# Sharing the column scaling of the token tiles between VectorE and GpSimd in a hybrid decoder layer

## The diff under test

VectorE scales columns 0 to 767 of tiles 1 to 8 in its one instruction. GpSimd does columns 768 to 1023 in two products: by the norm weights right behind x_power of the tile, and, at the place of x_scale in its own order, by the power, broadcast along the row. The transpose waits for both engines. Tile 0 stays with VectorE.

```diff
+X_OWN = 768
...
+        x_nm = sem("x_nm")
+        x_np = sem("x_np")
... GpSimd
                     elif step == "x_power":
                         eng.wait_ge(x_ms, a + 1)
                         power(a, rs, ms, META if a == 0 else P).then_inc(x_rs, 1)
+                        if a > 0:
+
+                            if a == 1:
+                                eng.wait_ge(norm_in, 16)
+                            eng.wait_ge(x_sq, a + 1)
+                            eng.tensor_tensor(x_buf[a][:, X_OWN:D], x_buf[a][:, X_OWN:D], norm_row[:, X_OWN:D], ALU.mult).then_inc(x_nm, 1)
+                    elif step == "x_scale" and a > 0:
+                        eng.wait_ge(x_nm, a)
+                        eng.wait_ge(x_rs, a + 1)
+                        eng.tensor_tensor(x_buf[a][:, X_OWN:D], x_buf[a][:, X_OWN:D], rs[:, a:a + 1].to_broadcast([P, D - X_OWN]), ALU.mult).then_inc(x_np, 1)
... VectorE, x_scale
-                        eng.scalar_tensor_tensor(x_buf[a][0:n, 0:D], x_buf[a][0:n, 0:D], rs[0:n, a:a + 1], norm_row[0:n, :], ALU.mult, ALU.mult).then_inc(x_n, 1)
+                        own_cols = D if a == 0 else X_OWN
+                        eng.scalar_tensor_tensor(x_buf[a][0:n, 0:own_cols], x_buf[a][0:n, 0:own_cols], rs[0:n, a:a + 1], norm_row[0:n, 0:own_cols], ALU.mult, ALU.mult).then_inc(x_n, 1)
... TensorE, x_turn
                         eng.wait_ge(x_n, a + 1)
+                        if a > 0:
+                            eng.wait_ge(x_np, a)
```

## What the kernel has to compute

```python
def rmsnorm(x, w):
    xf = x.astype(jnp.float32)
    y = xf * lax.rsqrt(jnp.mean(xf * xf, axis=-1, keepdims=True) + NORM_EPS)
    return (y * w.astype(jnp.float32)).astype(x.dtype)

h = jnp.concatenate([meta, x], axis=1)            # 16 + 1024 rows of 1024
u = rmsnorm(h, norm_w[layer])
proj = jnp.einsum('bld,de->ble', u, w_in[layer])  # all branches read u
...
h = h + jnp.einsum('ble,ed->bld', y, w_out[layer])
return rmsnorm(h, final_norm_w)[:, N_META:]
```

## Where the time went without the edit

| | |
|---|---|
| median of 3 runs | 1040.9 us (1040.41 to 1040.98) |
| profiled execution, its own time | 1040.4 us |
| span of its trace | 1038.7 us |
| mean granted clock of TensorE, share of full | 0.991 |
| TensorE matmuls busy (share of span) | 1010.6 us (97%) |
| VectorE busy | 623.7 us (60%) |
| ScalarE busy | 443.3 us (43%) |
| GpSimd busy | 253.9 us (24%) |

### Profiler output for the unedited kernel

How to read it: one execution, slowest core, us unless ns; L and a number is a source line. 1 busy time by engine, 2 the same in 40 slices (tenths; PEclk the granted TensorE clock), 3 DMA queues, 4 the chain that set the end, 5 groups by cost and what they waited for, 6 DMA issues and landing times.

```text
span 1038.7 us, 16326 instructions
## 1 busy us (share of the span) xinstructions
PE 1010.6 (97%) x6177; PEld 923.9 (89%) x6177; DVE 623.7 (60%) x1199; ACT 443.3 (43%) x1020; POOL 253.9 (24%) x222
## 2 busy tenths in 40 slices
PE   3999999999999999999999999999999999999996
PEld 3889999998999999989999999899999898888885
DVE  7545766446257664462576644625766546798866
ACT  6324434343444343434343344343433443644555
POOL 3012341333223413332224133322241330000002
PEclk8999999999999999999999999999999999999999
DMA  8012222221142232211422322114223203994313
GB/s 271 1 44 81 100 67 88 73 62 44 43 139 97 66 90 75 62 42 41 143 89 72 91 75 62 41 41 142 86 71 93 77 30 106 369 377 142 93 51 162
DMA packets 105945, 101.22 MB, mean 97 GB/s; under 512 B 6022, under 2 KB 79852, under 8 KB 105868
## 3 DMA queue, kind: packets, MB, share of 16 engines
q1 hardware_dynamic: 105868, 100.18, 30.0%
HBM read 79.11 MB, written 21.05 MB: 96 GB/s over the span
## 4 chain that ended last, share of the span: by engine, by line
PE 93%; DVE 3%; issue 1%; ACT 1%; DMA 1%; POOL 0%; POOLq 0%; SPq 0%; DVEq 0%; ACTq 0%
PE ps L1601 51%; PE ps L1610 13%; PE ps L1802 9%; PE ps L1586 5%; PE ps L1767 3%; PE ps L1816 2%; PE ps L1745 2%; PE ps L1746 2%; PE ps L1818 1%; PE ps L1822 1%; PE ps L1693 1%; PE ps L1768 1%; PE ps L1787 1%; DMA conv_u<-in_norm_w 1%; PE ps L1749 0%
## 5 line engine op out<-in xcount | busy, mean ns | idle before, releaser
L1601 PE MATMUL ps<-u_hi,w_hi 128*128 128x348 f32 (+3 forms) x1024 | 364.7, 356 | 0.0
L1601 PE MATMUL ps<-u_lo,w_hi 128*128 128x348 f32 (+3 forms) x1024 | 348.4, 340 | 0.0
L1601 PE MATMUL ps<-u_hi,w_lo 128*128 128x348 f32 (+3 forms) x1024 | 347.7, 340 | 0.0
L908 POOL TENSOR_TENSOR w_lo<-w_raw,w_hi 128x1024 fp32r<-128x1024 f32 (+1 forms) x56 | 123.0, 2196 | 344.6 <-ACT w_hi L998 273.1
L1601 PEld LDWEIGHTS ps<-u_hi,w_hi 128*128 128x128 f32 x1024 | 194.3, 190 | 11.4
L1601 PEld LDWEIGHTS ps<-u_hi,w_lo 128*128 128x128 f32 x1024 | 193.5, 189 | 11.0
L1601 PEld LDWEIGHTS ps<-u_lo,w_hi 128*128 128x128 f32 x1024 | 194.0, 189 | 10.3
L899 POOL TENSOR_TENSOR small<-small,m_half 128x1 f32<-128x1 f32 (+2 forms) x57 | 41.6, 731 | 333.7 <-DVE small L1547 144.8
L1382 DVE TENSOR_REDUCE small<-ps 128x1 f32<-128x144 f32 (+7 forms) x64 | 49.6, 774 | 96.0 <-PE ps L1749 95.5
L1802 PE MATMUL ps<-w_hi,u_hi 128*128 128x256 f32 x256 | 73.1, 286 | 0.0
L1802 PE MATMUL ps<-w_lo,u_hi 128*128 128x256 f32 x256 | 71.9, 281 | 0.0
(11 more groups left out here) (302 smaller groups left out, 1743.2 us busy)
## 6 DMA issues: line engine op xcount, KB each, us to landing
w_raw<-in_w_in SPq DMA_DIRECT2D x56, 512.0 KB, 4.1
acum_b<-acum_scratch SPq DMA_DIRECT2D x32, 256.0 KB, 4.3
acum_b<-in_w_out SPq DMA_DIRECT2D x22, 256.0 KB, 4.3
work<-in_w_out SPq DMA_DIRECT2D x16, 256.0 KB, 4.0
t_scratch<-work SPq DMA_DIRECT2D x16, 256.0 KB, 2.2
t_scratch<-acum_b SPq DMA_DIRECT2D x16, 256.0 KB, 2.6
y_scratch<-ys SPq DMA_DIRECT2D x8, 512.0 KB, 4.0
work<-in_x SPq DMA_DIRECT2D x4, 1024.0 KB, 8.5
```

The source lines that it names most:

```text
L908: eng.tensor_tensor(w_lo[:, a % 2, ks, :], w_raw[:, a % 2, ks, :], w_hi[:, a % 2, ks, :].bitcast(F32), ALU.subtract).then_inc(w_lo_ok, 1)
L1601: ins = eng.matmul(dst, w[:, k, 0:m], u[:, k, cols], start=(k == 0 and n == 0), stop=(k == KD - 1 and n == 2))
```

## Measured

New time over old: 1.0020, so close to no change.

The changed kernel takes 1042.44 us, the median of 20 runs (1041.65 to 1044.45), against 1040.44 us for the kernel before (20 runs, 1039.77 to 1041.66). The ratio is 1.0020, 95% interval 1.0014 to 1.0026: 2.0 us slower. The profiled execution took 1042.96 us, its span is 1041.2 us.

The account below looks back on a forecast made before the run. The prediction took the early chain through VectorE's scalings of tiles 1 and 5 to tile 5's transpose as the bound. Up to 0.9 us gained against interference and GpSimd's order summed to 0.5 us lost: 1041.4 us, 8 in 10 within 1040.2 to 1042.6.

Parts of the forecast that it names:

- The place: First 36 us: what counts is when tile 5's transpose starts (23.64 us before); later scalings have slack, everything behind shifts.
- The removed term: VectorE's scalings of tiles 1, 4 and 5: a quarter of 1.27 us removed, about 0.3 us each, at most 0.9 us.
- The interference: VectorE at about half speed while both engines read two operands; tile 1's 768 columns end 0.3 to 0.4 us late.
- The wait for the second product: Tile 5: GpSimd's last product follows the weight split, pushed back 0.65 us; transposable at 24.0 to 24.4 us, not 23.64.
- The sum: Whole kernel: a loss of 0.5 us, with 0.9 us of gain as the other bound.
- The sign: Whole kernel: a loss of 0.5 us; chances by the 0.2% bound: faster 0.04, the same 0.85, slower 0.11.
- both places of the loss: VectorE's scaling slowed beside GpSimd (tile 1, 0.3 to 0.4 us late); tile 5's last product behind the delayed weight split.
- The way to a loss of 0.2%: A loss above 0.2% (2.1 us) would need TensorE's slow first matmuls to last longer, too; slower given 0.11.

## Afterwards

### Why the prediction was right in kind, and what it mis-sized

The main cause of the 2.0 us: GpSimd's second product of token tile 5 (the one by the power) stood in GpSimd's order behind a half weight split and another subtraction, and VectorE and GpSimd took turns, one whole instruction after the other, while both read two operands from SBUF. Tile 5's transpose on TensorE, from which TensorE alone has the chain of waits for a while, started 16.43 us after the start of tile 0's scaling before and 18.40 us after it with the change, 1.97 us later.

- **The place was right.** The prediction said that only the start of tile 5's transpose counts and that all behind it shifts along. The chain from tile 6's transpose to TensorE's next wait for VectorE kept its length (32.70 us before, 32.68 us after), as did the 977.7 us behind it, and the 1.97 us in the stage stand against 2.0 us in the medians.
- **The removed term was right.** It was put at up to 0.9 us over three scalings. With GpSimd's products left out and VectorE at 768 columns, tile 5's transpose started 0.99 us earlier, and the kernel took 1039.86 us against 1040.53 us, a difference in time whose interval still includes none.
- **The interference had the wrong form and too small a size.** The prediction let VectorE run at half speed beside GpSimd and GpSimd at full speed, from one scaling that took 1.47 us instead of 1.27. The trace shows whole instructions taking turns: GpSimd's weight split took 1.72 us instead of 1.27, tile 5's scaling of 768 columns beside it 2.02 us where one alone takes 1.02, ending 0.82 us after the split. For tile 1 the prediction had VectorE end last, 0.3 to 0.4 us late; there VectorE was only 0.1 us late, and GpSimd's second product, 1.21 us instead of 0.61, ended last, so that the transpose started 0.66 us late. Where VectorE read one of its operands from PSUM there was none of this: VectorE's subtraction for u_lo took 1.21 us beside GpSimd's work as without it. With the products computed into a scratch buffer that no transpose waits for, tile 5's transpose came 1.74 us later than without them. Part of that is the products themselves and part the weight split that they push into VectorE's instructions; no run separates the two.
- **The wait for the second product was sized too small, too.** The prediction had tile 5 ready at 24.0 to 24.4 us by adding 0.65 us to GpSimd's order; the product ended at 25.40 us, since the split and the subtraction ahead of it were each shut out by VectorE in turn, and the transpose began at 25.50. With no transpose held up by GpSimd's products, but the products still computed, it began 1.22 us earlier; 0.94 us of that is tile 5's own wait, the rest comes from the tiles before it. With the second product moved ahead of the split, all else kept, the kernel took 1040.93 us, 1.5 us less than the changed kernel.
- **The sum was a quarter of what came.** The prediction had tile 5's transpose 0.4 to 0.8 us late (24.0 to 24.4 instead of 23.64 us) and summed to a loss of 0.5 us. Measured at that transpose, the shorter scaling gave 0.99 us, the products cost 1.74 and the waits for them 1.22: 1.97 us late. The sign was right and both places of the loss were named; both were sized too small. That the time, 1042.44 us, still lies in the range (1040.2 to 1042.6 us) is in part luck: the forecast of 1041.4 us started from 1040.9 us, a median of three runs, and 20 runs of the same kernel gave 1040.44.
- **The way to a loss of 0.2% stays open.** The prediction thought that such a loss needs TensorE's slow first matmuls to last longer, too. The medians lose 0.19%, just less. The two traced executions differ by 2.6 us (1042.96 against 1040.4 us), 0.25%, and there the slow matmuls did last longer, by 0.64 us. How much of that is in the medians no run shows.

The Trainium skill, page "SBUF — State Buffer", section "SBUF: two separate sides", says that a GpSimd instruction that reads SBUF and a VectorE instruction with two SBUF inputs need the same pair of ports, that whichever starts first holds it for its whole instruction, and that the other blocks fully. This case's trace agrees: in the changed kernel tile 5's scaling, which started at 22.50 us, ended 0.82 us after GpSimd's 1.72 us instruction did, and that one 1.13 us after VectorE's 0.82 us instruction ahead of it. What no run here shows is that ports are the cause; the runs show the taking of turns.

### What to carry to other kernels

In this kernel, work given to GpSimd beside a VectorE step with two SBUF operands was not parallel work. Price such a split as if both engines stood in one queue, instruction by instruction; here the saved quarter of a scaling (0.27 us) was lost to a product of 0.64 us. Look for such turns in the trace of before: here they were there, where VectorE's half weight split beside GpSimd's took 1.37 us and ended 0.56 us behind it, against 0.68 us for the same split in the run without the products. Then follow the receiving engine's own order up to the new product: what stands ahead of it counts in full, stretched by the same turns. Before giving such a split up, move the late half of it ahead of work that nobody waits for yet; here that alone recovered about 1.5 of 2.0 us, to a time that cannot be told from that of the kernel before (ratio 1.0005, interval 0.9996 to 1.0014).

### What the runs showed of the hardware that was not expected

GpSimd's product with a broadcast operand costs what one with a full row does: 0.61 us against 0.64 us for 128x256 where nothing held it up, but 1.21 us where VectorE's scaling was under way (10.48 us, its end, plus 0.48 us). The changed kernel, GpSimd, tile 1 and tile 7:

```profile
9.03 0.64 POOL L921 TENSOR_TENSOR work<-work,conv_u 128x256 f32<-128x256 f32 x1
9.75 1.21 POOL L925 TENSOR_TENSOR work<-work,small 128x256 f32<-128x256 f32 x1
...
29.10 0.61 POOL L925 TENSOR_TENSOR ys<-ys,small 128x256 f32<-128x256 f32 x1
```

The granted clock did not tell how fast TensorE ran in this stage. In the kernel before it is 0.50, the lower level (1.2 GHz), from 18 to 27.1 us and 1.00 from 28 us, and matmuls of 348 columns start 0.29 us apart at 26.3 us. In the changed kernel it is 1.00 throughout, and yet the same matmuls started 0.29 to 0.30 us apart until 30.4 us. TensorE of the kernel before, then of the changed kernel:

```profile
26.27 0.49 PE L1601 MATMUL ps<-u_hi,w_hi 128*128 128x348 f32 x1
26.56 0.49 PE L1601 MATMUL ps<-u_lo,w_hi 128*128 128x348 f32 x1
```

```profile
29.56 0.49 PE L1615 MATMUL ps<-u_hi,w_lo 128*128 128x348 f32 x1
29.86 0.49 PE L1615 MATMUL ps<-u_hi,w_hi 128*128 128x348 f32 x1
...
31.71 0.32 PE L1615 MATMUL ps<-u_lo,w_hi 128*128 128x348 f32 x1
31.87 0.32 PE L1615 MATMUL ps<-u_hi,w_lo 128*128 128x348 f32 x1
```

In the changed kernel starts lie 0.30 us apart at 29.6 us and 0.16 us at 31.7 us. From tile 5's transpose to tile 6's it took 4.70 us before, 5.34 us in the changed kernel, and 4.86, 5.45 and 4.84 us in the runs without the products, with the products not waited for, and with the second product moved ahead. These are single executions; whether the kernel or the execution sets how much of the projection is slow stays open, and with it how much of this is in the medians.
